# Decoder layer on one core: scores of the next pair of sequences interleaved with the values of this pair

**Profile.** How to read it: one execution, slowest core, us unless ns; L and a number is a source line. 1 busy time by engine, 2 the same in 40 slices (tenths; PEclk the granted TensorE clock), 3 DMA queues, 4 the chain that set the end, 5 groups by cost and what they waited for, 6 DMA issues and landing times.

```text
span 4070.2 us, 48292 instructions
## 1 busy us (share of the span) xinstructions
PE 3275.5 (80%) x15896; PEld 2496.3 (61%) x15896; DVE 2137.9 (53%) x4199; ACT 1834.2 (45%) x3076; POOL 1263.3 (31%) x1181
## 2 busy tenths in 40 slices
PE   7986537256768899976599998865899999799997
PEld 6875422123545777654377776544677777588886
DVE  4333934952357853468783333787783333622223
ACT  3322315612356644565544446755644444333332
POOL 1333501223012631351272113521561112234444
PEclk9998768667778999998699999877899999899998
DMA  4334245336222231123222111232231112422221
GB/s 154 125 123 162 48 146 133 91 114 175 83 80 71 80 88 51 59 74 106 76 91 70 55 38 59 79 113 70 80 102 45 52 37 66 155 80 66 78 68 70
DMA packets 196085, 357.43 MB, mean 88 GB/s; under 512 B 55690, under 2 KB 109388, under 8 KB 194396
## 3 DMA queue, kind: packets, MB, share of 16 engines
q1 hardware_dynamic: 185052, 332.80, 25.7%
q0 software_dynamic: 10784, 21.55, 1.9%
HBM read 294.44 MB, written 67.01 MB: 89 GB/s over the span
## 4 chain that ended last, share of the span: by engine, by line
PE 47%; DVE 19%; issue 9%; ACT 6%; POOL 2%; SPq 2%; DMA 2%; POOLq 0%; ACTq 0%; DVEq 0%
PE r L1498 14%; PE r L1513 12%; PE po L1562 6%; PE tr L1553 3%; PE sc L1541 3%; DVE junk_v_b L2163 3%; DVE trial_b L2115 3%; PE r L1476 3%; DVE up_b L2019 2%; DVE dn_b L2019 2%; PE sc L1540 2%; ACT junk_a_b L1813 1%; POOL acc_b L1937 1%; DVE acc_b L2067 1%; PE r L1625 1%
## 5 line engine op out<-in xcount | busy, mean ns | idle before, releaser
L1513 PE MATMUL r<-dn_b,h_b 128*128 128x512 f32 x2880 | 743.8, 414 | 114.3 <-ACT part_b L1771 58.1
L1513 PEld LDWEIGHTS r<-dn_b,h_b 128*128 128x128 f32 x2880 | 560.7, 199 | 268.9 <-ACT part_b L1771 68.8
L1498 PE MATMUL r<-x_hi_b,up_b 128*128 128x512 f32 x2048 | 664.3, 398 | 11.3 <-DVE x_lo_b L2039 10.3
L1937 POOL TENSOR_TENSOR acc_b<-acc_b,part_b 128x512 f32<-128x512 f32 x356 | 485.0, 1381 | 585.6 <-ACT part_b L1771 585.1
L1813 ACT ACTIVATE junk_a_b<-score_b,trial_b 128x384 int8<-128x384 f32 (+13 forms) x266 | 347.8, 1307 | 340.4 <-DVE trial_b L2115 324.9
L1498 PEld LDWEIGHTS r<-x_hi_b,up_b 128*128 128x128 f32 x2048 | 392.2, 192 | 103.1 <-DVE x_lo_b L2039 11.5
L1498 PE MATMUL r<-x_lo_b,up_b 128*128 128x512 f32 x1024 | 404.8, 395 | 0.0
L1918 POOL TENSOR_TENSOR hr_b<-hr_b 128x512 f32<-128x512 f32 x128 | 138.1, 1079 | 792.8 <-ACT hr_b L1758 792.8
L1842 ACT ACTIVATE pT_b<-tr 128x512 f32<-128x512 f32 (+3 forms) x320 | 169.1, 529 | 386.3 <-PE tr L1553 385.6
L1771 ACT ACTIVATE part_b<-r 128x512 f32<-128x512 f32 x371 | 214.3, 594 | 260.0 <-PE r L1513 187.1
L2019 DVE TENSOR_TENSOR dn_b<-raw_b,dn_b 128x1024 fp32r<-128x1024 f32 x120 | 172.1, 1434 | 269.7 <-ACT dn_b L1716 269.1
(11 more groups left out here) (380 smaller groups left out, 6003.8 us busy)
## 6 DMA issues: line engine op xcount, KB each, us to landing
raw_b<-w_up SPq DMA_DIRECT2D x128, 512.0 KB, 3.7
raw_b<-w_down SPq DMA_DIRECT2D x128, 512.0 KB, 3.6
kv_b<-kv_pages SPq DMA_DIRECT2D x128, 128.0 KB, 2.9
kv_b<-kv_pages POOLq DMA_DIRECT2D x128, 128.0 KB, 3.0
raw_b<-w_out SPq DMA_DIRECT2D x64, 256.0 KB, 3.0
x_tok_sb<-x_all SPq DMA_DIRECT2D x17, 512.0 KB, 4.3
xT_sb<-xT_all SPq DMA_DIRECT2D x17, 512.0 KB, 4.5
kic_b<-kidx_d SPq DMA_DIRECT2D x4, 2048.0 KB, 8.5
```

Of the source, the lines that this page charges most:

```text
L1498: mm = pe.matmul(x[:, 0:w], wt[:, c], y[:, k], start=k == n == 0, stop=(k, n) == (KD - 1, 2))
L1513: mm = pe.matmul(x[:], f[:, tok], w[:, col], start=c == n == 0, stop=(c, n) == (KQ - 1, 2))
L1937: pool.tensor_tensor(dst, dst, part[:, add_no[key] % 2, :], ALU.add).then_inc(add_pool, 1)
```

**Old kernel.**

| what | value |
|---|---|
| median of 3 runs | 4069.95 us (4060.89 to 4078.72) |
| profiled execution, its own time | 4071.88 us |
| profiled execution, its span | 4070.2 us |
| PE busy | 3275.5 us, 80% of the span |
| DVE, ACT, POOL busy | 53%, 45%, 31% of the span |
| first score matmul of the samples (L1625) starts | 836.5 us |
| last value matmul of the samples (L1655) starts | 1073.6 us |
| L1625 PE, scores of chunks of 512, x128 | 50.3 us busy |
| L1655 PE, values of chunks of 512, x512 | 36.7 us busy |
| L1640 PE, transposes of the probabilities, x132 | 26.0 us busy |

**Task.**

```python
# b: sequence (8), q: its 8 tokens, k: 4096 cached + 8 new keys, n: 2 KV heads, g: 4 query heads for each
logits = einsum('bqngd,bqknd->bqngk', q, k) * HEAD_DIM ** -0.5
logits = where(selected, logits, NEG)          # the 256 keys chosen by the indexer, as a mask here
p = softmax(logits, axis=-1)
o = einsum('bqngk,bqknd->bqngd', p, v)
```

**Patch.** The scores of pair r+1 are placed between the values of pair r, three chunks behind them, and are written to `sprob` where the transposes of pair r have already read it. Scores use `ring[0]` alone, transposes `ring[1]` alone, values `ring[2]` as before. Each score or transpose now waits for the copy of the one before it to be done, where it waited for that of the one before the last. The exponential of pair r+1 comes after the first step of the output of pair r. The slots and their loads stay as they are, with the SV units.

```diff
-    CUT = 2064
+    CUT, BEHIND = 2064, 3
...
+        scores = lambda r, cs: [(("SS", r, c), 1.5) for c in cs if r < NPAIR]
+        out += scores(0, range(NC + 2)) + [(("SE", 0), 3.0)]
         for r in range(NPAIR):
-            out += [(("SS", r, c), 1.5) for c in range(NC + 2)] + [(("SE", r), 3.0)]
-            out += [(("SV", r, c), 1.5) for c in range(NC + 3)] + [(("SO", r, k), 1.0) for k in range(3)]
+            for c in range(NC + 3):
+                out += [(("SV", r, c), 1.5)] + scores(r + 1, [c - BEHIND] * (c >= BEHIND))
+            out += scores(r + 1, range(NC + 3 - BEHIND, NC + 2)) + [(("SO", r, 0), 1.0)]
+            out += [(("SE", r + 1), 3.0)] * (r + 1 < NPAIR) + [(("SO", r, k), 1.0) for k in (1, 2)]
...
 # PE, sample_scores
-                    if c < 2 and r:
-                        pe.wait_ge(aTs_ok, 4 * r)
-                    wait(pe, ss_free, n - 1)
-                    x = ring[n % 2]
+                    if c == 0 and r > 1:
+                        pe.wait_ge(aTs_ok, 4 * (r - 1))
+                    wait(pe, ss_free, n)
+                    x = ring[0]
...
 # PE, sample_values
-                        if c >= 2:
-                            pe.wait_ge(st_free, n - 1)
+                        wait(pe, st_free, n)
...
-                            mm = pe.transpose(ring[n % 2][0:m, k * P:(k + 1) * P], sprob[:, at_:at_ + m], ident[:])
+                            mm = pe.transpose(ring[1][0:m, k * P:(k + 1) * P], sprob[:, at_:at_ + m], ident[:])
...
 # PE, SO 1
+                        pe.wait_ge(ss_free, (NC + 1) * min(u[1] + 2, NPAIR))
...
 # ACT, SV: reads ring[1] in place of ring[n % 2]
...
 # DVE, SS
-                        if k == 0 and r:
-                            dve.wait_ge(st_full, (NC + 2) * r)
-                        dve.tensor_scalar(sprob[:, k * KC:k * KC + m], ring[n % 2][:, 0:m], 1.0, -3e38, ALU.mult, ALU.max,
+                        if r:
+                            dve.wait_ge(st_full, (NC + 2) * (r - 1) + k + 1)
+                        dve.tensor_scalar(sprob[:, k * KC:k * KC + m], ring[0][:, 0:m], 1.0, -3e38, ALU.mult, ALU.max,
```

More of the change, by code:

```diff
@@ L1888, in sample_part @@
                         if c < NC:
-                            act.activation(pTs[:, n % 3], ring[n % 2][:].rearrange("p (k q) -> p k q", q=P), ACT.Copy).then_inc(st_free, 1)
+                            act.activation(pTs[:, n % 3], ring[1][:].rearrange("p (k q) -> p k q", q=P), ACT.Copy).then_inc(st_free, 1)
                         else:
-                            act.activation(pTs[0:DECT, n % 3, 0, :], ring[n % 2][0:DECT, 0:P], ACT.Copy).then_inc(st_free, 1)
+                            act.activation(pTs[0:DECT, n % 3, 0, :], ring[1][0:DECT, 0:P], ACT.Copy).then_inc(st_free, 1)
                     elif u[0] == "SO" and u[2] == 2:
```

**Forecast.** It took page loads to bound the first two cycles, and TensorE and stalls the third. Its terms, -5 - 10 + 7, were given as about -8 to -12 us, and it predicted 4059 us, range 4034 to 4082.

**Outcome.** New time over old: 1.0079, so slower.

The kernel became slower: 4104.86 us median of 7 runs (4091.35 to 4109.12) against 4069.29 us for the kernel before, measured again beside it (4060.89 to 4078.72). The ratio is 1.0079, with a 95% interval of 1.0067 to 1.0091. The profiled execution has a span of 4103.3 us.

A forecast was written before the change was run, and what follows sets the result against it.

The forecast's parts named there:

- the first two cycles are bound by page loads: Pairs 1 to 3: SyncE's page issues, 4.3 us per chunk of four, set the pace, not TensorE; some 48 us a cycle.
- moving scores between values fills time that loads set anyway: First two cycles: interleaving fills TensorE time already set by page loads; nothing expected from the first, about 5 us from the second.
- one bank for the first pair's scores costs 7 us: First pair's scores: each waits for VectorE's 0.69 us copy and signals, about 0.9 us for each of 8, 7 us more.
- the first cycle stays as it was, and the second gains 5 us: First transposes of pair 1 to pair 3: nothing from the first cycle (49.4 us), about 5 us from the second (59.6).
- the third cycle gains 10 us by filling stalls: Pair 3 to pair 4, 78.4 us, with prompt attention: fewer phases and values filling holes gain about 10 us.
- The stall of 10.85 us for queries: Third cycle: TensorE waits 10.85 us for queries whose load stood behind page loads in SyncE's queue; values could fill it.
- the last pair's values stay as they are: Pair 4's values: no scores left to mix with, so no change expected.
- The way to the other side: Page loads wait on scores three chunks back: about 1 us per chunk of three pairs, some 25 us, 4087 us; slower overall 0.12.
- that loop: Page loads depending, through TensorE's order, on scores that wait for loads; costs time if longer than three issues of 4.3 us.
- the sum: Samples' attention: -5 (second cycle) - 10 (third) + 7 (first scores' bank), given as about -8 to -12 us; 4059 us taken.

**Why the prediction was wrong.**

The forecast was 4059 us, some 10 us under the kernel before; the changed kernel came out 36 us over it. The main cause of the loss is the single PSUM banks that the interleaving needed, one for scores and one for transposes where both had alternated between two: TensorE waits for each copy, 0.9 to 1.0 us, and its matmuls run at a lower clock (0.50 in place of 0.77 at the first pair's scores). With only the banks changed and the old order kept, the kernel took 4111.03 us against 4071.53 beside it, 40 us more. With only the first pair's scores put back on two banks, the changed kernel took 4083.92 us in place of 4104.86. With the second transposes of each pair put on the scores' bank, free at that time, and the next pair's exponential ordered ahead of the scaling of the old output as well, it took 4069.68 us, level with the kernel before, although still interleaved.

Point by point, where a cycle is the time from one pair's first transposes to the next pair's:

- That the first two cycles are bound by page loads, and that moving scores between values fills time that loads set anyway, was right. GpSimd's 32 page issues of the first cycle took 36.2 us in both kernels. With one transfer for four pages and the page table left out, at the old order, the two cycles fell from 49.5 and 59.6 to 39.4 and 46.0 us and the kernel from 4070.63 to 4037.22 us.
- That one bank for the first pair's scores costs 7 us (0.9 us of waiting for each of 8 chunks) was right in its mechanism and named half of its size: the stretch from the first scores to the first transposes grew by 13.7 us. The wait was 0.9 to 1.0 us as forecast. The prediction took the matmuls at the duration they had before, and they slowed down with the wait: four took 1.97 us in every chunk in place of 1.08, and the granted clock was 0.50, the 1.2 GHz level, in place of 0.77. The Trainium skill, "TensorE: Matmul & The Clock Gate", Part 1, says that the default state of the clock is throttled and that activity releases it; the trace agrees, with 0.50 where TensorE paused after each chunk and 0.77 where it ran through.
- That the first cycle stays as it was, and the second gains 5 us, failed: they grew by 5.1 and 6.0 us. A cycle bound by loads is head, loads and tail, and the change lengthened the two ends. In the head, three sets of transposes in one bank wait twice for ScalarE's copies, 0.69 us each, and the first page load is issued 7.85 us after the first transposes in place of 5.6 (878.21 - 870.36, and 861.10 - 855.48). In the tail, from the last page issue to the next transposes, 10.4 us took the place of 7.6 (924.82 - 914.40, and 904.94 - 897.33), 2.01 us of it the scaling of the old pair's output, placed ahead of the next pair's maximum on VectorE. With the second transposes on a second bank and the exponential first, these two times of the first cycle were 6.0 and 8.3 us, and the first two cycles 51.0 and 61.3.
- That the third cycle gains 10 us by filling stalls failed: it grew from 78.2 to 86.0 us. The stall of 10.85 us for queries was gone, but 7.5 us of waits for score copies in the one bank took its place, and TensorE was busy for 74.6 us in place of 62.3 with about the same number of matmuls (388 and 386), at a granted clock of 0.68 in place of 0.81. In a twin that differed only in the banks of the first pair's scores, this cycle had 0.82 and took 75.5 us. So at about the old clock the cycle gained 2.7 us in place of 10, and the lower clock turned that into a loss; what lowered it there stays open.
- That the last pair's values stay as they are nearly held: 33.1 us for 31.1. They have no scores between them, but their transposes too use one bank now.
- The way to the other side that the prediction named, page loads held back by scores three chunks behind (4087 us), is not what happened: the page issues kept their 36.2 us in the first cycle, and from first to last 44.4 us in the second, where they had 45.3. In the third they took 42.7 us in place of 33.7, but there TensorE waited for copies of scores and of probabilities, not for pages, and in the twin with two banks for the first scores, in the same order, they took 34.6. With the old order and single banks, where that loop doesn't exist, the loss was there in full.

The step that failed is the sum: it counted the price of single banks for the first pair alone and at full matmul speed, and it credited the interleaving with 15 us. (Its terms add up to 8 us less than before, which is 4062 us; it took 4059.) The runs showed that price in every pair: with the banks alone changed, the stretch of the first scores grew by 13.7 us, the three cycles by 4.5, 4.8 and 13.6, and the last pair's values by 1.7. They showed no gain of the interleaving on balance: the kernel with some banks given back and the exponential first was level with the kernel before (ratio 0.9998, 0.9987 to 1.0008). It still had 10.0 us of waits for score copies from its one bank, so what the order would gain without them stays open.

**What to carry to other kernels.**

Interleaving two chains costs buffers: count first which producer loses its second bank, and price the wait for the consumer together with what the pauses do to TensorE's clock (3.4 us a chunk here, in place of 1.34, for a wait of 0.9). Where a transfer queue sets the pace of a loop, as here in the first cycle with 36.2 us of page issues in either order, reordering the compute inside it gained nothing, and what was added between the last transfer of one round and the first of the next was lost in full (2.2 us ahead of the first and 2.8 behind the last made 5.0). The lever was the cost of the transfers themselves: one for four pages, with the page table left out, took 33 us off. How much of that is fewer transfers, and how much the missing register loads or pages that lie side by side, was not separated. Put the step that the next round waits for, here the maximum, ahead of work of the old round that nothing waits for.

**What the runs showed of the hardware beyond what was expected.**

- Pauses of 0.9 to 1.0 us after every chunk of 2.5 us of matmuls went with a granted clock of 0.50 for all of 32.8 us; without them it had risen by the fourth chunk (four matmuls 1.98, 1.97, 1.45, 1.08 us), and giving the first scores their second bank back brought the stretch from 0.50 to 0.88.
- The same instructions in the same order ran at a granted clock of 0.68 in one kernel and 0.82 in its twin, 86.0 against 75.5 us. The waits for score copies were 7 in both, 7.5 and 8.3 us in all, so their sum doesn't tell the two apart; what does is not shown.
- One transfer of four pages side by side in place of four through a page table took 10.1 and 13.6 us off two cycles that each load eight chunks.
